# Up projection of a gated MLP with the tokens stationary, in thirds of 32, in four column tiles of TensorE

## The chip, the cores and the metric

The kernel runs on all 8 cores of one Trainium2 chip. The cores don't exchange data: each computes 64 of the 512 tokens of the output, and reads all weights of the second half of the layer for itself. The metric is the device time of the slowest core, in microseconds (us). A core has five engines that run on their own and meet at semaphores: TensorE (PE, with its weight loads as PEld), VectorE (DVE), ScalarE (ACT), GpSimd (POOL) and SyncE (SP), which here issues nearly all DMAs.

## The reference, cut to what matters

```python
D_MODEL = 1024; SEQ = 512; D_FF = 2816; FFN_CONV = 3
def conv_glu_ffn(xn, w_up, conv_ffn, w_down):
    h = causal_dwconv(xn @ w_up, conv_ffn)        # (512, 1024) @ (1024, 5632), then 3 taps along the tokens
    gate, up = jnp.split(h, 2, axis=-1)
    return (jax.nn.silu(gate) * up) @ w_down      # (512, 2816) @ (2816, 1024)

def reference(...):
    h = x
    h = h + hybrid_mixer(rmsnorm(h, norm1_g[l]), ...)   # three branches, merged by gates, then w_o
    h = h + conv_glu_ffn(rmsnorm(h, norm2_g[l]), w_up[l], conv_ffn[l], w_down[l])
    return rmsnorm(h, norm_f)
```

All is float32. The change is in `conv_glu_ffn` alone; the mixer ahead of it stays as it is.

## The kernel before

A core keeps a window of tokens that ends with its own 64. For the MLP it needs 66 of them (`ROWS`), since the convolution looks two tokens back.

**The residual and its factor.** After the last product with `w_o` (L506 to L508) VectorE adds the residual (`res`, L1703), TensorE turns it in two halves (`residual_turn`, L861), and VectorE writes it times the gain as `r32`: eight blocks of 128 channels, each 66 tokens wide, channels on the partitions (L1707). `r32` lacks the factor 1 / rms of each token; VectorE works that out meanwhile (`row_factor`), and TensorE makes a row of it (`factor_row`, L907), which ScalarE copies to `rf_row` (L1170).

**The up projection.** A hidden tile `kf` is one gate block and one up block of 128 hidden channels; there are 22. For each, `up_tile` runs 2 x 8 matmuls (L902): the weights 128x128 are stationary and the tokens move, 128 columns, of which 66 count. Two hidden tiles fill a PSUM bank of `acc` (four blocks), and make a group; there are 11 groups (`N_UP`). For each group VectorE copies 66 of each 128 columns times `rf_row` to `u_sb` (L1726), makes three products with the taps (L1721) and two sums (L1733, L1735); ScalarE takes tanh (L1175), and VectorE makes the hidden tiles of it (`hidden`, L1741, L1744). The two banks of `acc` take turns.

**The down projection.** For each hidden tile TensorE runs two matmuls (L926) with `hT` (128x64) stationary and 512 columns of the down weights moving. Their outputs lie on partitions 0 to 63 and 64 to 127 of one bank, so the two are column tiles of the array, 64 wide. After the last of them come the sum, the last norm and the store (L1753 to L1773, L1181 to L1186).

**The weights' way in.** All weights come in half groups of 1 MiB (128 partitions x 8 KiB), one DMA each, all issued by SP in one order. An up half holds one hidden tile. There are 22 up halves and 11 down halves. The ring has nine buffers (`ring`), and SP issues the fetch of an up half once TensorE has signalled the last matmul on the half that lay in its buffer, nine earlier (`fetch`, L417, a wait on `up_mm`). Eight of the down halves (`AHEAD`) have buffers of their own, `dn0` to `dn7`, and are issued in between (L440): one after each of the up halves 8, 10, 12, 14, 16, 18, 20 and 21 (`AHEAD_AFTER`). Ahead of the first of them SP issues two small copies of the residual (`res2`, 0.25 MiB in all, L439). The last three down halves go through the ring. TensorE waits for all eight ahead of the first down matmul.

Of the kernel before, what the change touches and what calls it, by code (L numbers as in the profile page):

```python
# [20 lines left out]
ALU = mybir.AluOpType  # L21
# [40 lines left out]
G_DN = G_UP + N_UP  # L62
# [30 lines left out]
AHEAD_AFTER = [2 * G_UP + j for j in (8, 10, 12, 14, 16, 18, 20, 21)]  # L93
# [22 lines left out]
C_ID, C_ONE, C_FOLD = 0, 1, 2  # L116
NCONST = 3
# [16 lines left out]
for _n, _w in (("g1", KT), ("g2", KT), ("conv_qkv", 3 * H * 4), ("conv_sc", H * 3), ("conv_ffn", KF * 2 * 3),  # L134
               ("gdn_norm", 1), ("a_log", H), ("dt_bias", H), ("fox_bias", H), ("valid", NT)):
    PRM[_n] = slice(_at, _at + _w)
    _at += _w
# [49 lines left out]
    "rt_mm": "four blocks of it turned", "r32_ok": "with the gain", "rfd_ok": "diagonal of 1 / rms", "rfr_mm": "row of it", "rfr_ok": "its copy",  # L187
    "up_mm": "gate and up block of a hidden tile", "uc0_ok": "two of the taps' products of a group", "ucp_ok": "the third (the bank is read)", "uc2_ok": "all three added",
    "uth_ok": "tanh of the gate / 2", "usg_ok": "2 silu(gate)", "hid_ok": "hidden blocks of a group", "ahead_in": "down weights landed that are fetched during the up projection",
# [5 lines left out]
def build(nc, xT, xres_d, consts, masks_d, amask_d, params, w_small, gf_d, wstream, out):  # L195
    ctx = ExitStack()
    with ctx:
# [3 lines left out]
        def overlay(*groups):  # L201
# [41 lines left out]
        (x_in, fk, fvt, mg, mg2, u_sb, rf_row, rf_diag, both) = overlay(  # L243
            [("x_in", [P, KT, T])],
            [("fk", [P, H, T]), ("fvt", [P, H, NT, P])],
            [("mg", [P, D]), ("mg2", [P, GRP]), ("u_sb", [P, 2, 4, ROWS]), ("rf_row", [P, ROWS]), ("rf_diag", [P, ROWS]),
# [98 lines left out]
        def complete(eng, a):  # L345
# [3 lines left out]
            elif a >= A_UP:  # L349
                eng.wait_ge(sig["up_mm"], 2 * (a - A_UP) + 2)  # L350
# [45 lines left out]
        def _(sp):  # L396
            def fetch(q):
# [18 lines left out]
                c = q % 2 * HALF_GRP  # L416
                sp.dma_start(ring[BUFFER[q]][:, :], wstream[q // 2, :, c:c + HALF_GRP]).then_inc(ring_in[BUFFER[q]], 16)  # L417
# [12 lines left out]
            for q in range(2, HALVES):  # L430
# [3 lines left out]
                if q in AHEAD_AFTER:  # L434
                    i = AHEAD_AFTER.index(q)
                    if i == 0:
# [4 lines left out]
                      .then_inc(sig["ahead_in"], 16)  # L441
# [32 lines left out]
        def _(pe):  # L474
# [414 lines left out]
            def up_tile(kf):  # L889

                a, q = A_UP + kf // 2, 2 * G_UP + kf
                if kf % 2 == 0:
                    bank_free(a)
# [11 lines left out]
            def factor_row():  # L905
                pe.wait_ge(sig["rfd_ok"], 1)
                pe.matmul(fb[2][:, 0:ROWS], ones[0:ROWS, :], rf_diag[0:ROWS, :], start=True, stop=True).then_inc(sig["rfr_mm"], 1)  # L907

            residual_turn(1)
            for kf in range(KF):  # L910
                up_tile(kf)
                if kf == 2:
                    factor_row()


            for k in range(KF):
                pe.wait_ge(sig["hid_ok"], k // 2 + 1)
# [3 lines left out]
                elif k == 0:  # L921
                    pe.wait_ge(sig["ahead_in"], 16 * AHEAD)
# [10 lines left out]
        def _(act):  # L933
# [236 lines left out]
            act.copy(rf_row[:, :], fb[2][:, 0:ROWS]).then_inc(sig["rfr_ok"], 1)  # L1170

            def u_tanh(g):
                act.wait_ge(sig["uc2_ok"], g + 1)
                gate = yc[:, g % 2, :, :].rearrange("p (j two) t -> p j two t", two=2)[:, :, 0, :]
# [713 lines left out]
```

## Time and profile before

| | us |
|---|---|
| device time, median of 3 runs | 411.11 (411.02 to 411.60) |
| the profiled execution: device time | 412.16 |
| its span on the slowest core, core 2 | 410.4 |
| spans of the eight cores | 407.3 to 410.4 |

| engine | busy us | share |
|---|---|---|
| PE | 388.1 | 95% |
| PEld | 309.6 | 75% |
| DVE | 250.6 | 61% |
| ACT | 157.1 | 38% |
| POOL | 128.9 | 31% |

The span is the time from the first to the last instruction of one core; around it lie 1.8 us that belong to the device time. The busy time of PE is modelled, as its matmuls are pipelined: a matmul's record is longer than the spacing of the matmuls. A float32 matmul leaves two records. In the page's 40 slices the row of the DMA reads 9 tenths or more in each slice from about 300 us to 380 us, at 337 to 349 GB/s.

### The profile page before, as it was taken

Reading aid. Unit: us, or ns where it says so; the run is one execution under the profiler, and the core shown is the slowest. Engines: PE = TensorE matmul, PEld = TensorE weight load, DVE = VectorE, ACT = ScalarE, POOL = GpSimd, SP = SyncE. Lnnn points to the kernel's source line nnn. Section 1 sums busy time; section 2 is a strip of 40 time slices with the busy share of each in tenths; the row PEclk is TensorE's granted clock in tenths of the full one; section 3 lists DMA queues with packets and bytes.
Section 4 is the critical chain, followed back from the end, with each engine's and each line's share of the span. In section 5 each row is a group of like instructions: output and inputs, shape, how many; then the busy total and the mean of one; then the engine's idle time right before and its main releaser. Section 6 shows DMA issues by size and latency. Waiting matters only on the chain.

```text
span 410.4 us, 6053 instructions; the slowest of 8 cores (407.3 to 410.4 us)
## 1 busy us (share of the span) xinstructions
PE 388.1 (95%) x2258; PEld 309.6 (75%) x2258; DVE 250.6 (61%) x551; ACT 157.1 (38%) x324; POOL 128.9 (31%) x118
## 2 busy tenths in 40 slices
PE   8799999798999999989999899999899999999993
PEld 3576888587888887867888778844469999999630
DVE  1779799886457554897749967264862543525303
ACT  3915544432363435765775677414320000000001
POOL 0110014135754254687996778300000000000000
PEclk9999899989999999999999999999999999999997
DMA  8993622023253132685448785698799999999300
GB/s 199 336 339 136 172 90 102 0 104 102 104 162 101 46 105 100 216 299 206 145 168 272 247 283 173 200 311 297 276 288 355 337 340 349 341 347 345 137 0 26
DMA packets 13338, 83.66 MB, mean 204 GB/s; under 512 B 1595, under 2 KB 1851, under 8 KB 3837
## 3 DMA queue, kind: packets, MB, share of 16 engines
q1 hardware_dynamic: 13229, 83.15, 60.3%
q8 instruction: 18, 0.29, 0.3%
q10 hardware_dynamic: 80, 0.13, 0.1%
q14 instruction: 11, 0.09, 0.1%
HBM read 82.75 MB, written 0.26 MB: 202 GB/s over the span
## 4 chain that ended last, share of the span: by engine, by line
PE 67%; DVE 17%; POOL 6%; ACT 4%; issue 3%; DMA 2%; SPq 0%; ACTq 0%; DVEq 0%; POOLq 0%
PE acc L902 19%; PE acc L530 5%; PE gb L926 5%; PE acc L506 4%; PE acc L507 4%; PE acc L508 4%; PE acc L476 4%; PE acc L478 4%; PE acc L477 3%; DVE w_l L1305 3%; POOL w_l L1193 3%; DVE cy L1357 3%; DMA x_in<-xT_in 2%; PE gb L676 2%; PE gb L693 2%
## 5 line engine op out<-in xcount | busy, mean ns | idle before, releaser
L941 ACT CAST w_h<-ring 128x512 fp32r<-128x512 f32 x136 | 81.6, 619 | 68.5 <-PE acc L478 36.1
L1193 POOL TENSOR_TENSOR w_l<-ring,w_h 128x512 fp32r<-128x512 f32 x51 | 72.6, 1431 | 44.4 <-ACT w_h L941 44.2
L1305 DVE TENSOR_TENSOR w_l<-ring,w_h 128x512 fp32r<-128x512 f32 x68 | 60.3, 896 | 29.4 <-ACT w_h L941 29.2
L902 PE MATMUL acc<-r,ring 128*128 128x128 f32 x576 | 65.5, 275 | 0.0
L902 PEld LDWEIGHTS acc<-r,ring 128*128 128x128 f32 x576 | 64.9, 192 | 0.0
L476 PE MATMUL acc<-xg_h,w_h 128*128 128x512 f32 x112 | 48.1, 430 | 0.0
L478 PE MATMUL acc<-xg_h,w_l 128*128 128x512 f32 x112 | 44.8, 400 | 0.0
L477 PE MATMUL acc<-xg_l,w_h 128*128 128x512 f32 x112 | 44.8, 400 | 0.0
L506 PE MATMUL acc<-w_h,xw_h 128*128 128x512 f32 x96 | 43.0, 447 | 1.0 <-DVE w_l L1305 0.6
L507 PE MATMUL acc<-w_l,xw_h 128*128 128x512 f32 x96 | 38.0, 396 | 0.0
L508 PE MATMUL acc<-w_h,xw_l 128*128 128x512 f32 x96 | 37.9, 395 | 0.0
L1726 DVE TENSOR_TENSOR u_sb<-acc,rf_row 128x264 f32<-128x264 f32 x11 | 4.8, 433 | 41.9 <-PE acc L902 34.2
L1261 POOL TENSOR_TENSOR olev<-lt,msk 128x256 f32<-128x256 f32 x24 | 21.1, 882 | 25.9 <-DVE lt L1468 21.0
L1175 ACT ACTIVATE yth<-yc 128x128 f32<-128x128 f32 x11 | 3.4, 310 | 67.0 <-DVE yc L1735 67.0
L478 PEld LDWEIGHTS acc<-xg_h,w_l 128*128 128x128 f32 x112 | 21.6, 193 | 5.0
L476 PEld LDWEIGHTS acc<-xg_h,w_h 128*128 128x128 f32 x112 | 21.9, 196 | 3.8 <-issue 0.2
L477 PEld LDWEIGHTS acc<-xg_l,w_h 128*128 128x128 f32 x112 | 21.9, 195 | 3.8 <-issue 0.2
L506 PEld LDWEIGHTS acc<-w_h,xw_h 128*128 128x128 f32 x96 | 18.2, 189 | 5.0 <-issue 1.0
L508 PEld LDWEIGHTS acc<-w_h,xw_l 128*128 128x128 f32 x96 | 18.0, 188 | 4.4
L507 PEld LDWEIGHTS acc<-w_l,xw_h 128*128 128x128 f32 x96 | 18.2, 189 | 3.4 <-issue 1.0
L1357 DVE SCALAR_TENSOR_TENSOR cy<-yq,prm,cy 128x511 f32<-128x511 f32 (+2 forms) x24 | 17.9, 748 | 1.4 <-ACT cy L989 0.8
L676 PEld LDWEIGHTS gb<-xi,olev 128*128 128x128 f32 x96 | 14.2, 190 | 4.8 <-issue 3.0
(307 smaller groups left out, 651.0 us busy)
## 6 DMA issues: line engine op xcount, KB each, us to landing
ring<-wstream_in SPq DMA_DIRECT2D x58, 1024.0 KB, 6.5
dn<-wstream_in SPq DMA_DIRECT2D x8, 1024.0 KB, 15.8
rows_ring<-wstream_in SPq DMA_DIRECT2D x5, 1024.0 KB, 6.7
xw_ring<-wstream_in SPq DMA_DIRECT2D x3, 1024.0 KB, 9.5
x_in<-xT_in SPq DMA_DIRECT2D x4, 512.0 KB, 9.6
ring<-wstream_in SPq DMA_DIRECT2D x2, 512.0 KB, 8.6
msk<-masks_in SPq DMA_DIRECT2D x1, 832.0 KB, 9.9
xres<-xres_in SPq DMA_DIRECT2D x1, 264.0 KB
```

Source lines behind the costliest of these rows:

```text
L476: pe.matmul(o, wh, xh, start=start, stop=False)
L477: pe.matmul(o, wh, xl, start=False, stop=False)
L478: return pe.matmul(o, wl, xh, start=False, stop=stop)
L506: pe.matmul(o, xh[:, k, :], h, start=k == 0, stop=False)
L507: pe.matmul(o, xh[:, k, :], l, start=False, stop=False)
L508: pe.matmul(o, xl[:, k, :], h, start=False, stop=k == KT - 1).then_inc(sig["w_used"], 1)
L676: mm = pe.matmul(gb[0][:, P * i:P * i + P], olev[lev % 2][:, i, :], interleaved(xi, lev, i), start=True, stop=True)
L902: mm = pe.matmul(acc[a % 2][:, c:c + P], w[:, at_w:at_w + P], r32[:, k * ROWS:k * ROWS + P], start=k == 0, stop=k == KT - 1)
L941: act.copy(high_of(p, hf), piece_raw(p, hf)).then_inc(sig["hi_ok"], 1)
L1193: pool.tensor_tensor(low_of(p, 1), piece_raw(p, 1), high_of(p, 1).bitcast(F32), ALU.subtract)\
L1305: dve.tensor_tensor(low_of(p, 0), piece_raw(p, 0), high_of(p, 0).bitcast(F32), ALU.subtract)\
L1357: return dve.scalar_tensor_tensor(out=y[:, back:n], in0=x[:, 0:n - back], scalar=tap, in1=y[:, back:n], op0=ALU.mult, op1=ALU.add)
```

## The change

The roles of the operands in the up projection are swapped. The tokens become stationary, 32 at a time: three thirds (`r`), tokens 0 to 31, 32 to 63 and 64 to 95, where 66 and up are neighbours' columns or padding that nobody reads. The weights move, in four streams that go to four column tiles of the array, 32 columns wide each; their outputs lie on partitions 0 to 31, 32 to 63, 64 to 95 and 96 to 127 of one bank, with one bank for each third. An up half is now a slice `k` of 128 input channels for a third of the hidden channels: 4 streams x 512 columns for the first two (`n` = 0, 1), 4 x 384 for the last (`UP_TILES`), which makes halves of 0.75 MiB. There are 24 of these, and 22 MiB as before.

After eight slices ScalarE copies the three banks to `ev`, times the factor of each token, now a column (`copy_out`). TensorE turns the blocks back, three transposes for a group (`up_turn`), and VectorE multiplies with the taps straight from the bank; its copy `u_sb` goes. The turns of a third stand behind slices 1 and 4 of the next third; those of the last stand among the down matmuls, at hidden tiles 4 and 10. The constants have one tile more, of 64 KiB. The down halves are issued after slices 15 to 19 and 21 to 23, and have two semaphores, for four each.

```diff
+UP_TILES = (4, 4, 3)
+G_DN = G_UP + KT * len(UP_TILES) // 2
...
-AHEAD_AFTER = [2 * G_UP + j for j in (8, 10, 12, 14, 16, 18, 20, 21)]
+AHEAD_AFTER = [2 * G_UP + j for j in (15, 16, 17, 18, 19, 21, 22, 23)]
...
-                eng.wait_ge(sig["up_mm"], 2 * (a - A_UP) + 2)
+                eng.wait_ge(sig["ut_mm"], a - A_UP + 1)
...
-                sp.dma_start(ring[BUFFER[q]][:, :], wstream[q // 2, :, c:c + HALF_GRP]).then_inc(ring_in[BUFFER[q]], 16)
+                c, n = q % 2 * HALF_GRP, HALF_GRP
+                if 2 * G_UP + 2 * KT <= q < 2 * G_DN:
+                    n = 4 * UP_TILES[2] * P
+                sp.dma_start(ring[BUFFER[q]][:, 0:n], wstream[q // 2, :, c:c + n]).then_inc(ring_in[BUFFER[q]], 16)
...
+            def up_slice(n, k):
+                q = 2 * G_UP + n * KT + k
+                cols = UP_TILES[n] * P
                 landed(pe, q)
                 w = ring[BUFFER[q]]
-                for j in range(2):
-                    c = (2 * (kf % 2) + j) * P
-                    for k in range(KT):
-                        if kf == 0 and j == 0 and k in (0, 3):
-                            pe.wait_ge(sig["r32_ok"], k // 3 + 1)
-                        at_w = (j * KT + k) * P
-                        mm = pe.matmul(acc[a % 2][:, c:c + P], w[:, at_w:at_w + P], r32[:, k * ROWS:k * ROWS + P], start=k == 0, stop=k == KT - 1)
+                if n == 0 and k in (0, 3):
+                    pe.wait_ge(sig["r32_ok"], k // 3 + 1)
+                for r in range(3):
+                    at_x = k * ROWS + 32 * r
+                    for j in range(4):
+                        mm = pe.matmul(up_banks(n)[r][32 * j:32 * j + 32, 0:cols], r32[:, at_x:at_x + 32],
+                                       w[:, j * cols:(j + 1) * cols], start=k == 0, stop=k == KT - 1)
                 mm.then_inc(sig["up_mm"], 1)
...
+            def up_turn(n, m):
+                a = A_UP + 4 * n + m
+                if m == 0:
+                    pe.wait_ge(sig["ev_ok"], 3 * n + 3)
+                if n == 0 and m == 0:
+                    pe.wait_ge(sig["rfr_ok"], 1)
+                bank_free(a)
+                for r in range(3):
+                    mm = pe.transpose(four(acc[a % 2])[:, :, 32 * r:32 * r + 32], ev[:, r, m * P:(m + 1) * P], ident)
+                mm.then_inc(sig["ut_mm"], 1)
...
-            for kf in range(KF):
-                up_tile(kf)
-                if kf == 2:
-                    factor_row()
+            for n in range(3):
+                for k in range(KT):
+                    up_slice(n, k)
+                    if n == 0 and k == 3:
+                        factor_columns()
+                    if n and k in (1, 4):
+                        for m in range(2):
+                            up_turn(n - 1, m + (2 if k == 4 else 0))
             for k in range(KF):
+                if k == 4:
+                    up_turn(2, 0)
+                    up_turn(2, 1)
+                if k == 10:
+                    up_turn(2, 2)
                 pe.wait_ge(sig["hid_ok"], k // 2 + 1)
...
-                elif k == 0:
-                    pe.wait_ge(sig["ahead_in"], 16 * AHEAD)
+                elif k % 8 == 0:
+                    pe.wait_ge(sig[f"ahead_in{k // 8}"], 64)
...
+            def copy_out(n):
+                cols = UP_TILES[n] * P
+                act.wait_ge(sig["up_mm"], KT * (n + 1))
+                if n:
+                    act.wait_ge(sig["ut_mm"], 4 * n)
+                for r in range(3):
+                    act.activation(ev[:, r, 0:cols], (gb if n == 1 else fb)[r][:, 0:cols], ACT.Copy, scale=rf_col[:, r:r + 1])\
+                       .then_inc(sig["ev_ok"], 1)
...
+            for n in range(3):
+                copy_out(n)
+                for m in range(UP_TILES[n]):
+                    u_tanh(4 * n + m)
...
-                dve.tensor_tensor(u, four(acc[(A_UP + g) % 2])[:, :, 0:ROWS],
-                                  rf_row[:, :].unsqueeze(1).broadcast_to([P, 4, ROWS]), ALU.mult).then_inc(acc_free[(A_UP + g) % 2], 1)
-                read_out(dve, A_UP + g)
                 product(y, 2)
                 product(ytap[:, 0, :, :], 1).then_inc(sig["uc0_ok"], 1)
-                product(ytap[:, 1, :, :], 0).then_inc(sig["ucp_ok"], 1)
+                product(ytap[:, 1, :, :], 0).then_inc(acc_free[(A_UP + g) % 2], 1)
```

## Rows read from the trace of the kernel before

**Rows 1.** The cores: span and mean granted clock of TensorE.
```profile
core 2: 410.4 us, clock 0.985
core 3: 407.8 us, clock 0.997
```

**Rows 2.** The chain that ended last, in order of time: start us, us, what.
```profile
294.74 0.44 PE fb L729 x4
...
304.97 10.84 PE acc L902 x96
315.81 0.17 PE fb L907 x2
315.98 67.94 PE acc L902 x608
383.92 19.06 PE gb L926 x88
...
403.07 0.70 DVE res L1753
```

**Rows 3.** Windows of the up stage: busy of each engine, PEclk, DMA share, GB/s.
```profile
305.00:310.00 5.00, 5.00 (x46) 5.00 (x46) 3.04 (x17) 0.20 (x2) 0.00 (x0) 1.00 0.96 323
310.00:384.50 74.50, 74.50 (x666) 74.07 (x667) 29.19 (x82) 3.31 (x11) 0.00 (x0) 1.00 0.98 341
```

**Rows 4.** Three weight DMAs: half 8, `dn7`, the last; issue, then time to landing.
```profile
L417 SPq DMA_DIRECT2D ring<-wstream_in x1: 328/328/328, 299.9 to 299.9; - x1
DMA to landing us min/median/max: 11.0/11.0/11.0
...
L440 SPq DMA_DIRECT2D dn<-wstream_in x1: 653/653/653, 352.2 to 352.2; - x1
DMA to landing us min/median/max: 23.3/23.3/23.3
...
L417 SPq DMA_DIRECT2D ring<-wstream_in x1: 328/328/328, 362.5 to 362.5; - x1
DMA to landing us min/median/max: 22.0/22.0/22.0
```

**Rows 5.** Timeline of the down stage, weight loads of two tiles; then its matmuls' group.
```profile
384.33 0.14 PEld L926 LDWEIGHTS gb<-dn,hT 128*64 128x64 f32 x2 [0.29 <-issue]
384.76 0.14 PEld L926 LDWEIGHTS gb<-dn,hT 128*64 128x64 f32 x2 [0.28 <-issue]
...
L926 PE MATMUL gb<-dn,hT 128*64 128x512 f32 x64 | 14.0, 594 | 0.0
```

**Rows 6.** Groups by shape: a copy of a bank by ScalarE; count | busy us, mean ns.
```profile
L1035 ACT ACTIVATE qtok<-acc,col 128x512 f32<-128x512 f32 x2 | 1.4, 684 | 0.0
```

**Rows 7.** Timeline of one group on VectorE and ScalarE: start us, us, what.
```profile
383.96 0.43 DVE L1726 TENSOR_TENSOR u_sb<-acc,rf_row 128x264 f32<-128x264 f32 x1 [3.79 <-PE acc L902]
...
386.35 0.31 ACT L1175 ACTIVATE yth<-yc 128x128 f32<-128x128 f32 x1 [6.84 <-DVE yc L1735]
...
387.02 0.29 DVE L1744 SCALAR_TENSOR_TENSOR hT<-ysg,yc 128x128 f32<-128x128 f32 x1
```

**Rows 8.** Timeline of TensorE around its longest idle time before the up stage.
```profile
78.05 0.39 PE L478 MATMUL acc<-xg_h,w_l 128*128 128x512 f32 x1
80.60 1.75 PE L646 MATMUL gb<-kb,kv 128*128 128x128 f32 x8 [2.17 <-DVE kb L1445]
```

**Rows 9.** Windows behind it, columns as in rows 3.
```profile
80.00:81.00 1.00, 0.40 (x3) 0.40 (x4) 1.00 (x2) 1.00 (x4) 0.00 (x0) 1.00 0.00 0
81.00:82.00 1.00, 1.00 (x8) 1.00 (x7) 0.82 (x3) 0.79 (x2) 0.00 (x0) 0.50 0.00 0
83.00:84.00 1.00, 1.00 (x4) 0.81 (x3) 0.94 (x3) 0.00 (x0) 0.00 (x0) 0.50 0.70 139
84.00:85.00 1.00, 1.00 (x5) 0.81 (x4) 0.96 (x2) 0.00 (x0) 0.95 (x1) 0.80 0.93 352
```

**Rows 10.** Windows of the start, columns as in rows 3.
```profile
5.00:10.00 5.00, 4.85 (x11) 1.83 (x9) 1.49 (x3) 1.95 (x3) 0.00 (x0) 1.00 1.00 283
10.00:15.00 5.00, 3.55 (x13) 2.31 (x14) 3.67 (x6) 3.81 (x7) 0.00 (x0) 1.00 1.01 330
```

More of the change, by code:

```diff
@@ L186 @@
     "rsq_ok": "sum of its squares", "rf_ok": "1 / rms of the residual",
-    "rt_mm": "four blocks of it turned", "r32_ok": "with the gain", "rfd_ok": "diagonal of 1 / rms", "rfr_mm": "row of it", "rfr_ok": "its copy",
-    "up_mm": "gate and up block of a hidden tile", "uc0_ok": "two of the taps' products of a group", "ucp_ok": "the third (the bank is read)", "uc2_ok": "all three added",
-    "uth_ok": "tanh of the gate / 2", "usg_ok": "2 silu(gate)", "hid_ok": "hidden blocks of a group", "ahead_in": "down weights landed that are fetched during the up projection",
+    "rt_mm": "four blocks of it turned", "r32_ok": "with the gain", "rfd_ok": "1 / rms by thirds of the tokens", "rfr_mm": "repeated for the four column tiles", "rfr_ok": "its copy",
+    "up_mm": "a slice of the contraction of a third of the up projection", "ev_ok": "a third of the tokens of it copied out, by 1 / rms", "ut_mm": "two gate and two up tiles turned",
+    "uc0_ok": "two of the taps' products of a group", "uc2_ok": "all three added",
+    "uth_ok": "tanh of the gate / 2", "usg_ok": "2 silu(gate)", "hid_ok": "hidden blocks of a group", "ahead_in0": "first four halves landed of the down weights fetched during the up projection", "ahead_in1": "the next four",
     "dn_mm": "a hidden tile's part of the down projection", "y_ok": "output before the norm", "fold_mm": "sums of squares of both halves added",
@@ L433, in _ @@
                 fetch(q)
-                if q in AHEAD_AFTER:
-                    i = AHEAD_AFTER.index(q)
+                for i, after in enumerate(AHEAD_AFTER):
+                    if after != q:
+                        continue
                     if i == 0:
@@ L1798, in columns, with tap_columns, group_taps @@
         return v.reshape(-1, P).T
-    def tap_columns(v, kinds):
+    def tap_columns(v):
         n = v.shape[0]
-        return v.reshape(n, kinds, -1, P).transpose(3, 2, 1, 0).reshape(P, -1)
+        return v.reshape(n, -1, P).transpose(2, 1, 0).reshape(P, -1)
+    first = [sum(UP_TILES[:n]) * 2 for n in range(3)]
+    slots = [first[n] + i * UP_TILES[n] + m for n in range(3) for m in range(UP_TILES[n]) for i in range(2)]
+    def group_taps(v):
+        v = v.reshape(3, 2, KF, P)[:, :, slots].reshape(3, 2, N_UP, 2, P)
+        return v.transpose(4, 2, 1, 3, 0).reshape(P, -1)
     w_in = w_in[0]
@@ L1823 @@
     groups += [moving(part(w_o[0], n, GRP)) for n in range(2)]
-    up = w_up[0].reshape(KT, P, 2, KF, P).transpose(1, 3, 2, 0, 4).reshape(P, KF // 2, KT * GRP)
-    groups += [up[:, n] for n in range(N_UP)]
+    up = w_up[0].reshape(KT, P, 2, KF, P)
+    halves_up = []
+    for n, nt in enumerate(UP_TILES):
+        w = up[:, :, :, first[n]:first[n] + 2 * nt].reshape(KT, P, -1)
+        halves_up += [np.concatenate([w[k], np.zeros((P, KT * GRP // 2 - w.shape[2]), w.dtype)], axis=1) for k in range(KT)]
+    groups += [np.concatenate(halves_up[2 * n:2 * n + 2], axis=1) for n in range(len(halves_up) // 2)]
+    down = w_down[0].reshape(KF, P, D)[slots].reshape(FF, D)
     for m in range(N_DN):
-        w = w_down[0][m * KD * P:(m + 1) * KD * P]
+        w = down[m * KD * P:(m + 1) * KD * P]
         g = moving(w)
@@ L1837 @@
     consts[:, C_ONE] = 1.0
+    consts[:, C_THIRD] = row % 32 == colm % 32
     masks = np.zeros((P, NMASK, P), np.float32)
```

53 lines of the change are left out of this document (23 added, 30 removed).

## The prediction

> **What bounds the kernel now.** I read the cores first [rows 1]: core 2 is the slowest at 410.4 us. Its clock is granted nearly whole, so nothing in the end stage needs a correction. The chain of waits in order of time [rows 2] then gives the whole end of the run as one piece of TensorE after another. The up matmuls run from 304.97 to 383.92 (10.84 + 0.17 + 67.94 = 78.95 us), the down matmuls for 19.06 us to 402.98, and from there to the last instruction there are 410.4 - 403.0 = 7.4 us of norm and store, which the change leaves alone. No wait of TensorE for a weight stands in that chain. The windows [rows 3] show the second limit right beside the first. From 305 to 384.5 the DMA share is 0.96 to 0.98 at 323 to 341 GB/s, while PE is full. So the up stage has two limits that are nearly equal, and taking work from TensorE alone runs into the other.
>
> The landings say how near that is [rows 4]. Up half 8 lands at 299.9 + 11.0 = 310.9. The last weight DMA of all lands at 362.5 + 22.0 = 384.5. Between them come up halves 9 to 21 (13 MiB), eight `dn` halves, three more down halves, and the 0.25 MiB of `res2`: 24.25 MiB in 73.6 us, or 3.035 us per MiB. The order is that of issue: `dn7` lands at 352.2 + 23.3 = 375.5, and the three halves issued after it take 9.0 us more, 3.0 each.
>
> **TensorE's part.** A 128x128 weight tile costs now 78.78 us / 352 matmuls = 0.224 us. After the change a slice is 3 thirds x 4 streams x 512 columns. The price of a stream is in the down stage [rows 5]: two loads for two 64-wide column tiles every 0.43 us (384.33, 384.76), and two records to a float32 matmul, so two matmuls of 512 columns on two column tiles take 0.858 us together. One record by itself is 594 ns long, and the whole stage is 44 matmuls in 19.06 us = 22 x 0.858 + 0.19. So the two streams run at once, each as fast as if alone. Whether four do, no row shows. From both sides: four at once, 0.858 us for four; no more than two at once, 1.716. I take four at once, since going from one stream to two cost nothing. A slice is then 3 x 0.858 = 2.57 us, a slice of 384 columns 1.93, and the stage 16 x 2.57 + 8 x 1.93 = 56.6 us for TensorE alone, 22 less than now.
>
> The turns come on top. Four transposes of 128x128 take 0.44 us (L729) [rows 2], so three cost 0.33 us. Eight such groups stand in the up stage (2.6 us), three among the down matmuls (1.0 us). The factor's small matmul stays (0.17, as now).
>
> With TensorE alone the up stage would end at 304.97 + 56.6 + 2.6 + 0.2 = 364.4.
>
> **The DMA's part.** Nothing changes up to half 8, which has landed by 310.9. Slices 0 to 7 end at 304.97 + 8 x 2.57 + 0.2 = 325.7, slices 8 to 15 with four turns at 347.6; their weights land 3.035 us apart up to slice 15 at 310.9 + 7 x 3.035 = 332.1, always 11 us or more ahead. The fetch of slice 9 can be issued when slice 0 is done, at 307.6, before half 8 has landed, and each later one 2.57 us after the other, faster than the transfers. So the DMAs stay full, and a total that is the same 33 MiB ends again at about 384.5. What counts is the order. After slice 15 come `res2` and `dn0`, slice 16, `dn1`, slice 17, and so on. Ahead of slice 23, the last, there are then 7 halves (9 to 15), 8 of 0.75 (16 to 23, 6 MiB), `dn0` to `dn6`, and 0.25: 20.25 MiB. It lands at 310.9 + 20.25 x 3.035 = 372.4. By the same count slice 18 lands at 348.8, 19 at 354.1, 20 at 359.4, 21 at 361.7, 22 at 367.0.
>
> TensorE reaches slice 16 at 347.6, slice 18 (after two turns) at 352.2, 19 at 354.1, and from there it waits: for slice 20 some 3.3 us, for 22 some 3, for 23 some 3.5. This is the new wait in the place of the work removed. It ends the up stage at 372.4 + 1.93 = 374.3, 9.6 us earlier than now instead of 19.6. The bounds of this term: halves of 6 KiB a partition could move as slowly as the DMAs at the start, 283 GB/s against 341 [rows 3, 10]; for 6 MiB that adds 18.2 x (341/283 - 1) = 3.7 us. The nearest row is that of the 8 KiB rows, so I take nothing. At the other end lies 364.4, if the waits weren't there.
>
> **Behind the up stage.** The down matmuls take the same 19.06 us. They now hold three groups of turns on the path, 1.0 us. The array changes between 32-wide, 128-wide and 64-wide tiles. Rows 2 and 5 bound a change: at 383.92 the array goes from 128-wide to 64-wide tiles, and the stage is 0.19 us longer than its 22 x 0.858. Two places with two changes each cost 0 to 0.8 us; I take 0.4. The Trainium skill (TensorEngine Tiling (Array Packing), Key Properties) says that changing the tiling mode drains TensorE; by that rule the four changes come to the upper 0.8 us, if the 0.19 is such a drain.
>
> What feeds these turns is hidden. Copying a bank takes ScalarE 0.68 us [rows 6], so three of them end at 374.3 + 2.1 = 376.4, while TensorE is at hidden tiles 0 to 3 until 374.3 + 3.4 = 377.7. A group costs VectorE and ScalarE now 387.31 - 383.96 = 3.35 us [rows 7], and 2.9 without `u_sb` (0.43). So groups 8 and 9 are ready at about 381 and 384.5, and wanted at hidden tiles 16 and 18 (389 and up); group 10, turned at 384.1, at about 387.5, wanted at 393. In the up stage groups 0 to 3 (turned from 330.8 to 340) are done by 345, before the copies of the second third. Without the DMA's wait groups 6 and 7 would be the tight ones: turned at 356, their tanh would hold up `copy_out(2)` to about 362, still before 364.4. SP's waits lie ahead of the DMAs they guard by 10 us and more from slice 15 on. `dn4` to `dn7`, wanted at hidden tile 8 (381.2), have landed by 375.4, and the last down half (384.5) is wanted at tile 20 (392).
>
> **The clock.** In the trace 2.2 us of idle TensorE [rows 8] were followed by half clock (1.2 GHz for 2.4) from about 81 to 84.4 [rows 9], 1.7 us of work lost. The new waits of 3 to 3.5 us are longer than that. A fall during them costs nothing while TensorE waits anyway. It costs where it covers slice 23 and the first down matmuls: 0 to two such stretches, 3.4 us. I take half of one, 0.9. The Trainium skill (TensorE: Matmul & The Clock Gate, HAM oscillation) tells of a kernel whose every tile waited for a DMA and then ran at half clock; by that rule slice 23 runs cold, and the sum is 1 to 2.5 us higher than mine.
>
> The new constant tile is 64 KiB in a stretch where the DMAs are full at 330 GB/s [rows 10]: 0 to 0.2 us, I take 0.1.
>
> **The sum.** End of the up stage 374.3 + down 19.06 + turns 1.0 + tile changes 0.4 + clock 0.9 + constant 0.1 = 395.8, against 402.98: 7.2 us less. The profiled execution gives 412.16 - 7.2 = 405.0; it was 1.05 above the median of the runs, and I set the change against the median: 411.1 - 7.2 = **403.9 us**.
>
> **Rivals.**
> *Two streams at once, not four.* It works at L902's place, in every slice: four streams of float32 want twice what any row shows to be read from the ring at once. A slice costs 5.15 us, the stage 113.2 + 2.8 = 116.0 and ends at 421.0, then 20.5 us: 441.5, which is 38.5 later, 449.6 us. It decides from the point where the up stage ends after 402.98 - 20.5 = 382.5, that is where a slice costs over (77.5 - 2.8) / 22 = 3.4 us instead of 2.57, or 3.0 streams at once. For it: no row with four. Against: two streams showed no cost at all. 7 in 100.
>
> *Four streams, but not at four times the rate.* At a slice of 3.35 us the up stage takes 73.7 + 2.8 and ends at 381.5, behind the transfers, and the time is 411.1 - 1.0 = 410.1. A middle of this kind gets 10 in 100. The Trainium skill (TensorE: Matmul & The Clock Gate, Measured speedup vs the span model) has 3.07 times for four row tiles in place of 4, which by an estimate from that page is just this slice; it is one burst there and a stream of 200 here.
>
> *The down fetches don't hold the last up slices back.* Then TensorE's 364.4 counts, the waits and the 0.9 go, and the time is 9.9 + 0.9 less than my sum, 393.1. For it speaks no row; against it the order of the landings [rows 4]. 4 in 100.
>
> *Something late in the new chain* (ScalarE's copies, a bank, a wait of TensorE for a turn) that eats the 7 us, with a result at 411 to 416: 5 in 100. The change does what it says in all cases; it isn't a question of values.
>
> **The numbers.** The forecast holds 74 in 100, with a range of its own from 401.5 (no clock loss, no tile changes, some DMA rate gained) to 408 (both clock stretches, or slow 6 KiB rows). The range of 8 in 10 goes from 401 to 410, to take in a part of the second rival. Faster by over 0.2% (0.8 us, about what a measurement of this kernel can tell from none): 74 + 4 + 6 of the middle case = 84; within: 2; slower: 7 + 5 and 2 of the middle = 14.
>
> **What would show it.** Right: loads and matmuls of the first slices at 2.57 us a slice (12 matmuls, 24 records); the DMA share still 0.98 from 310 to 384, the last landing near 384; TensorE idle before slices 20, 22 and 23, released by the ring's DMA, with a fall of the clock behind it; the last up matmul at 374; down 20.5 us. Wrong: a slice of 3.4 us or over, a wait of TensorE for `ev` or for a bank of `acc` in the chain, or the last up slice landing well before 372.

## The result, and the profile after

The changed kernel takes **413.88 us** (median of 6 runs, 413.70 to 414.54) against 411.26 of the kernel before on the same chip: a ratio of 1.0051, with a 95% interval from 1.0035 to 1.0067. I had forecast 403.9 in a range from 401 to 410. It is slower by half a per cent where I had expected 1.8% less, so sign and size were both wrong. Each kernel has a second, slower state, in which the cores of one die show a lower clock: ratios with an interval leave such executions out, and in the first set below, whose rows have no interval, all executions of the kernel before were in it.

The cores, and the chain of waits in order of time on the slowest (start us, us, what), beside [rows 1, 2]:

```profile
core 6: 411.9 us, clock 0.979
...
305.50 10.44 PE fb L909 x96
315.94 0.32 PE acc L927 x2
316.25 10.44 PE fb L909 x96
326.69 5.15 PE gb L909 x48
331.84 0.80 PE acc L922 x6
332.65 7.86 PE gb L909 x72
340.51 0.81 PE acc L922 x6
341.31 7.23 PE gb L909 x65
348.55 31.49 DMA ring<-wstream_in
380.04 0.04 issue
380.08 3.11 PE fb L909 x24
383.19 4.26 PE gb L955 x16
387.45 0.81 PE acc L922 x6
388.25 5.30 PE gb L955 x24
393.56 0.48 PE acc L922 x3
394.04 10.47 PE gb L955 x48
...
404.60 0.70 DVE res L1788
```

L909 is the new up matmul, L922 the turns, L955 the down matmul. The chain is of another kind than before. Its longest piece is no longer TensorE: it is the DMA of slice 23, issued at 348.55 and landed at 380.04. TensorE then runs one slice and goes to the down stage at 383.19, where the kernel before did so at 383.92: 0.73 us earlier, though its up stage began 0.53 later. The down stage, with three groups of turns in it, ends at 404.51 instead of 402.98.

The weight loads of the first slice (timeline: start us, us, what) answer [rows 5]:

```profile
307.18 0.13 PEld L909 LDWEIGHTS fb<-ring,r 128*32 128x32 f32 x4 [0.30 <-issue]
307.61 0.13 PEld L909 LDWEIGHTS fb<-ring,r 128*32 128x32 f32 x4 [0.30 <-issue]
```

Four loads now stand where two did, at the same spacing of 0.43 us: four streams run at once at no cost. Four slices take 10.44 us, 2.61 each.

Slice 15 and slice 23: issue, and time to landing (one line of code in a stretch that holds one DMA), beside [rows 4]:

```profile
L422 SPq DMA_DIRECT2D ring<-wstream_in x1: 328/328/328, 324.2 to 324.2; - x1
DMA to landing us min/median/max: 11.4/11.4/11.4
...
L422 SPq DMA_DIRECT2D ring<-wstream_in x1: 2079/2079/2079, 348.5 to 348.5; - x1
DMA to landing us min/median/max: 31.5/31.5/31.5
```

Slice 15 lands at 335.6 (forecast 332.1), slice 23 at 380.0 (forecast 372.4). The windows (busy of PE, PEld, DVE, ACT, POOL, then PEclk, DMA share, GB/s), beside [rows 3]:

```profile
311.00:336.00 25.00, 25.00 (x232) 7.88 (x228) 3.20 (x10) 2.32 (x5) 0.00 (x0) 1.00 0.99 327
336.00:380.00 44.00, 32.30 (x302) 10.84 (x294) 15.86 (x47) 4.01 (x10) 0.00 (x0) 0.92 1.00 326
```

The DMAs are busy all the time and move 326 GB/s instead of 341: full queues at a lower rate. That is only half of the delay. In both kernels the same 20.25 MiB lie, in the order of issue, between the landing of half 8 and that of the last up half. The first line below is the kernel before over that time, the other two are the changed kernel:

```profile
311.00:372.60 61.60, 61.60 (x555) 61.60 (x554) 25.43 (x71) 3.00 (x10) 0.00 (x0) 1.00 1.00 346
311.00:380.00 69.00, 57.30 (x530) 18.72 (x522) 19.05 (x56) 6.33 (x15) 0.00 (x0) 0.95 0.99 326
380.00:391.90 11.90, 11.82 (x64) 4.00 (x66) 3.49 (x11) 1.84 (x4) 0.00 (x0) 0.86 0.67 240
```

The kernel before moved 346 x 61.6 = 21.3 MB, or 20.3 MiB, just the bytes of that order. The changed kernel moved 326 x 69.0 = 22.5 MB, or 21.5 MiB: when slice 23 landed, 1.2 MiB of the transfers issued behind it had been moved already. At 346 GB/s those take 3.6 us, and all 22.5 MB take 65.0 us instead of 69.0. So of the 7.4 us between the two, some 3.6 come from transfers that got ahead and 4.0 from the lower rate. Behind 380 us the DMA share is 0.67, as if a part of the 16 engines had run ahead and were done with the last transfers early; no view shows the engines one by one.

TensorE at its last waits, in the timeline:

```profile
368.55 2.14 PE L909 MATMUL fb<-ring,r 128*32 128x384 f32 x24
373.61 3.46 PE L909 MATMUL fb<-rows_ring,r 128*32 128x384 f32 x24 [2.91 <-DMA rows_ring<-wstream_in]
380.08 3.11 PE L909 MATMUL fb<-ring,r 128*32 128x384 f32 x24 [3.02 <-DMA ring<-wstream_in]
```

Slices 22 and 23 take 3.5 and 3.1 us where slice 21 takes 2.1, with waits of 3 us ahead of each: the clock has fallen. It is granted at 0.73 from 372 to 377 us and at 0.67 from 380.0 to 383.2.

### The profile page after: what moved, and what is told of

It is laid out like the page before. It is cut to its first block, busy times and chain, and to the rows that moved or that the text cites. A ratio compares the mean times of both kernels' runs of the same rounds, so it can differ in the third digit from the quotient of the medians.

```text
span 411.9 us, 5860 instructions; the slowest of 8 cores (407.2 to 411.9 us)
## 1 busy us (share of the span) xinstructions
PE 375.7 (91%) x2163; PEld 251.4 (61%) x2163; DVE 245.0 (59%) x540; ACT 162.5 (39%) x333; POOL 128.3 (31%) x118
## 4 chain that ended last, share of the span: by engine, by line
PE 58%; DVE 18%; DMA 10%; POOL 6%; ACT 3%; issue 3%; SPq 1%; ACTq 0%; DVEq 0%; POOLq 0%
DMA ring<-wstream_in 8%; PE fb L909 6%; PE gb L909 5%; PE acc L536 5%; PE gb L955 5%; PE acc L512 4%; PE acc L513 4%; PE acc L514 4%; DVE w_l L1345 3%; PE acc L482 3%; DVE cy L1397 3%; PE acc L483 3%; PE acc L484 3%; POOL w_l L1233 3%; DMA x_in<-xT_in 3%
## 5 line engine op out<-in xcount | busy, mean ns | idle before, releaser
L909 PE MATMUL fb<-ring,r 128*32 128x512 f32 (+1 forms) x288 | 31.3, 582 | 8.9 <-DMA ring<-wstream_in 8.9
L1761 DVE TENSOR_TENSOR yc<-acc,prm 128x256 f32<-128x256 f32 x11 | 4.6, 421 | 56.6 <-PE acc L922 56.6
L909 PEld LDWEIGHTS fb<-ring,r 128*32 128x32 f32 x288 | 9.2, 115 | 28.8 <-issue 16.6
L484 PEld LDWEIGHTS acc<-xg_h,w_l 128*128 128x128 f32 x112 | 21.3, 190 | 4.9
L1214 ACT ACTIVATE yth<-yc 128x128 f32<-128x128 f32 x11 | 3.4, 310 | 47.7 <-DVE yc L1770 47.7
L909 PE MATMUL gb<-ring,r 128*32 128x512 f32 x168 | 18.6, 593 | 0.0
```

What stands on the lines that cost most here:

```text
L484: return pe.matmul(o, wl, xh, start=False, stop=stop)
L909: mm = pe.matmul(up_banks(n)[r][32 * j:32 * j + 32, 0:cols], r32[:, at_x:at_x + 32], w[:, j * cols:(j + 1) * cols], start=k == 0, stop=k = ...
```

## The experiments

They ran in four sets, each on its own chip, and each kernel is compared with the kernel before on the chip of its set. The chips differ a good deal: that kernel took 433.4 us on the first, 412.1 on the second, 424.7 on the third, 412.6 on the fourth. On the first and the third the clock granted in the dense up stage is 0.81 to 0.89 (315 to 345 us, by core), and TensorE counts for more there. The changed kernel itself ran on neither of these two. Medians of all executions, in us; the ratio is to the kernel before, with its interval where one was worked out.

| set | kernel | us | ratio |
|---|---|---|---|
| 1 | late_down | 417.97 | 0.964 |
| 1 | old_order | 419.14 | 0.967 |
| 1 | full_rows | 422.81 | 0.976 |
| 1 | before_late | 432.50 | 0.998 |
| 2 | after_again | 413.66 | 1.0043 (1.0022 to 1.0064) |
| 2 | late_down_again | 405.20 | 0.9828 (0.9796 to 0.9859) |
| 2 | warm | 412.69 | 1.0003 (0.9971 to 1.0035) |
| 2 | light_pe | 412.87 | 1.0012 (0.9987 to 1.0036) |
| 3 | late_each | 408.49 | 0.9619 (0.9592 to 0.9646) |
| 3 | full_rows_again | 418.42 | 0.9851 (0.9821 to 0.9882) |
| 3 | old_order_again | 415.59 | 0.9793 (0.9769 to 0.9818) |
| 3 | spread | 416.41 | 0.9820 (0.9785 to 0.9855) |
| 4 | late_each_again | 402.63 | 0.9765 (0.9718 to 0.9811) |
| 4 | late_down_third | 406.36 | 0.9856 (0.9815 to 0.9897) |
| 4 | block | 416.42 | 1.0097 (1.0067 to 1.0128) |
| 4 | old_order_third | 416.88 | 1.0091 (1.0062 to 1.0120) |

Where a rate is called the mean of the eight cores, it is worked out from the GB/s of the same stretch on each core, in one execution of each kernel.

### The changed kernel once more

No edit; it gives the second set its reference.

> The changed kernel as it is, for its place beside the other kernels of this set on the same chip. On a chip that grants the clock whole in the up stage: 1.005 of the kernel before, as measured, with slices of 2.6 us. On one that grants 0.81 there (as in the set before this, where a slice took 3.19 us and the kernel before 433 us), TensorE's 22 us count fully, the transfers are no longer the limit, and the ratio is about 0.965.

1.0043, as in the first measurement. On its slowest core slice 23 lands at 378.9 and takes 4.07 us, at a granted clock of 0.50.

### All down halves last (late_down, late_down_again, late_down_third)

```diff
-AHEAD_AFTER = [2 * G_UP + j for j in (15, 16, 17, 18, 19, 21, 22, 23)]
+AHEAD_AFTER = [2 * G_UP + 23] * AHEAD
```

> The changed kernel with all eight down halves issued behind the last up slice (23), nothing else altered. Theory A (the down halves ahead of the last up slices hold TensorE back, the transfers as a whole are the limit): the last up slice lands about 20 us earlier, near 357 to 360, the up stage ends by TensorE's own work near 365, and the down matmuls then follow the landings; the last weight lands near 392 as in the changed kernel and the down stage ends 2 to 3 us behind it, near 394 instead of 404.5: 403 to 404 us. Rival B (what costs is the rate and the clock, the order hardly matters): within 2 us of 413.9.

> All down halves behind the last up slice, once more, now beside the changed kernel. Theory A (the seven down halves ahead of slice 23 hold TensorE back): where the clock is whole, the last up slice lands near 357 us, the up stage ends near 365 and the time is about 10 us under the changed kernel. Where it is 0.81, both are limited by TensorE until slice 20 or so, and it is 0 to 4 us under it. Rival B: no difference on either.

> All down halves last, two semaphores, beside the kernel with eight: 0.983 of the kernel before where the clock is whole (as in the set before last); above the kernel with eight semaphores by 4 us if the wait for four halves at once costs, by nothing if it doesn't.

On the two chips with whole clock 0.983 and 0.986, 8.5 us under the changed kernel in the second set. The first theory holds and its rival falls. Slice 23 lands at 354.2 instead of 378.9, TensorE never waits for an up slice, and the wait has gone to the down stage: 0.6 us ahead of hidden tile 0 and 3.8 ahead of tile 8. The chain of late_down_again:

```profile
352.32 26.55 DMA dn<-wstream_in
379.00 3.68 PE gb L955 x8
382.68 0.83 PE acc L922 x3
383.51 11.27 PE gb L955 x48
394.88 0.70 DVE res L1788
```

On the first chip, where slices took 3.19 us (12.74 for four in old_order's chain), it took 418.0 us against 433.4 of the kernel before. That gap is of the whole change together with the late order, and has no interval.

### A semaphore for each down half (late_each, late_each_again)

In the chain above hidden tile 8 waits for `dn7`, the last of four halves that share a semaphore. This kernel keeps all down halves last and gives each of the eight its own semaphore.

```diff
-AHEAD_AFTER = [2 * G_UP + j for j in (15, 16, 17, 18, 19, 21, 22, 23)]
+AHEAD_AFTER = [2 * G_UP + 23] * AHEAD
...
+        ahead_in = [(s, 32) for s in xin + first_in] + [(sig[f"ahead_in{j}"], 16) for j in range(2)]
...
-                      .then_inc(sig[f"ahead_in{i // 4}"], 16)
+                      .then_inc(ahead_in[i][0], 16)
...
-                elif k % 8 == 0:
-                    pe.wait_ge(sig[f"ahead_in{k // 8}"], 64)
+                elif k % 2 == 0:
+                    pe.wait_ge(*ahead_in[i])
```

> All down halves behind the last up slice, and a semaphore for each of the eight down halves instead of two for four each, so that the down matmuls follow the landings one by one. In the kernel with two semaphores hidden tile 8 waited for dn7 (378.9 us) though dn4 had landed at 369.9, and the down stage ended at 394.9. If that wait is the limit: the down stage ends with the last landing, 387.6 plus two hidden tiles and the sum, near 390: 400 to 401 us. If the chain of groups, turns and copies limits: 404 to 405.

> All down halves last, a semaphore for each of the eight, once more: on a chip that grants the clock whole. If hidden tile 8's wait for dn7 was the limit of the kernel with two semaphores (405.2 us there), this one ends its down stage 2 to 3 us behind the last landing (387.6 there), near 390, and takes 400 to 401 us, 4 us under the next kernel. If not: the same as the next kernel.

402.63 us, 3.7 less than with two semaphores on the same chip, and 0.9765 of the kernel before: it beats both kernels of the case. I had said 400 to 401 and 4 us. In the third set, where slices take 3 us, it took 408.5, so my 400 to 401 missed there. Its timeline on TensorE at the end shows what bounds it now:

```profile
385.03 1.94 PE L956 MATMUL gb<-ring,hT 128*64 128x512 f32 x8 [1.68 <-DMA ring<-wstream_in]
388.17 1.94 PE L956 MATMUL gb<-xw_ring,hT 128*64 128x512 f32 x8 [1.21 <-DMA xw_ring<-wstream_in]
390.61 1.94 PE L956 MATMUL gb<-ring,hT 128*64 128x512 f32 x8 [0.49 <-DMA ring<-wstream_in]
```

Each of the last three halves is used as it lands. The stage ends with the last landing and one half's work, 1.94 us. What is left in it lies in the transfers: their rate, their bytes, and when the last one lands.

### The old order of the down halves (old_order, old_order_again, old_order_third)

```diff
-AHEAD_AFTER = [2 * G_UP + j for j in (15, 16, 17, 18, 19, 21, 22, 23)]
+AHEAD_AFTER = [2 * G_UP + j for j in (8, 10, 12, 14, 16, 18, 20, 21)]
```

> The changed kernel with the down halves issued where the kernel before issued them (after slices 8, 10, ..., 20, 21). Theory A: all eight instead of seven lie ahead of the last up slice, so it lands 3 us later and the time is about 3 us more, 417. On the rate from 311 to 336 us: if the order of the fetches (up halves one after the other, a deeper queue) took the rate from 349 to 327 GB/s, this kernel has 340 or more there; if TensorE's four streams or anything else of the new up stage did, it stays near 327.

> The changed kernel with the down halves issued as in the kernel before, on a chip where the transfers are the limit. If the run of up halves one after the other (9 to 15) is what took the DMAs from 338 to 325 GB/s between 311 and 336 us, this kernel is back at 337 or more there, and ends its transfers 2 to 3 us earlier; slice 23 then lands at the time of the changed kernel or up to 1 us later in spite of one more half ahead of it. If the order doesn't matter: 325 GB/s, and 3 us slower than the changed kernel.

> The changed kernel with the old order of the down halves, where the clock is whole. On the third chip its DMAs moved 339 GB/s from 311 to 336 us where three kernels with the new order moved 314 to 322 on the slowest core. If that is the order: 337 or more here too, against 325 in the changed kernel. If it was that chip's slower TensorE (slices of 3 us): 325.

In the fourth set 1.0091, about 2 us more than the ratio of the changed kernel would give (1.0043 to 1.0051), with intervals that just touch; 3 were expected. The rate is the finding. From 311 to 336 us, as the mean of the eight cores, it is 338 GB/s here and 342 in the third set. The kernels with the changed kernel's order in that stretch have 317 to 327: 319 and 317 in the fourth set (block, late_down_third), 327 and 322 in the third (full_rows_again, spread), 325 and 323 for the changed kernel itself. The kernel before has 337. So a run of up halves one after the other moves 3 to 6% less than up and down halves by turns, on both kinds of chip. The gain does not last: from 336 to 376 us this order has 327 GB/s in the fourth set (block has 327 too) and 332 in the third (spread has 337), and as the mean of the cores its last weight DMA lands at 389.9 us in the third set, as spread's does. The 2 to 3 us that I expected the transfers to end earlier there did not come. Core 2 of this kernel and core 4 of late_down_third, both slowest of their eight and of one set:

```profile
311.00:336.00 25.00, 25.00 (x236) 7.89 (x232) 2.47 (x8) 2.31 (x5) 0.00 (x0) 1.00 0.99 335
```

```profile
311.00:336.00 25.00, 25.00 (x236) 7.88 (x232) 2.42 (x8) 2.31 (x5) 0.00 (x0) 1.00 0.97 317
```

TensorE does the same work in both, and the share is nearly full in both.

### Whole rows in the last third (full_rows, full_rows_again)

```diff
-                    n = 4 * UP_TILES[2] * P
+                    n = HALF_GRP
```

> The changed kernel with whole 1 MiB halves fetched in the last third too (8 KiB rows, a quarter of them unused), so 2 MiB more. If a 6 KiB row takes the DMAs as long as an 8 KiB row: no change, within 1 us of 413.9. If the bytes count alone: 1.75 MiB more ahead of slice 23's last bytes, 2 MiB by its end, so 6 us more, 420. In between, the share tells how much of the 7.6 us by which slice 23 landed late is the smaller rows.

> Whole 1 MiB halves in the last third (2 MiB more), now on a chip where the transfers are the limit. In the set on the other chip its last 19 halves took 3.04 us each, and in the changed kernel the mix of 1 and 0.75 MiB took 56.2 us for 17 MiB, which leaves 2.85 us for a half of 0.75 MiB. If a 6 KiB row among 8 KiB rows costs nearly an 8 KiB row: slice 23 lands within 2 us of the changed kernel's, 0 to 2 us slower than it. If the bytes count: 6 us slower.

2 MiB more cost 2.0 us beside spread in the same set (418.42 against 416.41), where the bytes alone would cost 6. Spread, described below, stands in for the changed kernel, which this set lacks. From slice 15's landing to slice 23's it takes 47.7 us for 15.25 MiB on the slowest core, 3.13 a MiB; spread takes 44.6 for 13.25. At 3.13 for the whole halves, a half of 0.75 MiB took 2.74 us, 88% of the time for 75% of the bytes. The windows of full_rows_again and of spread:

```profile
336.00:376.00 40.00, 36.28 (x324) 12.32 (x316) 17.76 (x53) 4.01 (x10) 0.00 (x0) 0.89 1.00 347
```

```profile
336.00:376.00 40.00, 38.93 (x336) 13.28 (x332) 18.48 (x54) 4.32 (x11) 0.00 (x0) 0.83 1.00 340
```

As means of the eight cores it is 345 against 337 GB/s, and 333 for the changed kernel. That is 2% of rate. The larger part is again in transfers that get ahead: counted as for the changed kernel, 1.1 MiB of later transfers have been moved when slice 23 lands in spread and 0.6 in full_rows_again (means of the cores). So the 2.74 us are a time between landings, and the bytes themselves move faster than it says.

### All down halves in one block (block)

```diff
-AHEAD_AFTER = [2 * G_UP + j for j in (15, 16, 17, 18, 19, 21, 22, 23)]
+AHEAD_AFTER = [2 * G_UP + 15] * AHEAD
```

> The changed kernel with all eight down halves in one block behind slice 15, so that the last eight slices (6 KiB rows) follow one another. In the kernel with the down halves last such a run of eight took 18.9 us, 2.36 each; mixed one by one with down halves they took the transfers 2.7 to 2.85 each. If mixing the two row sizes costs: slice 23 lands at 311 + 24.5 + 8.25 x 3.0 + 18.9 = 379, 1 us earlier than in the changed kernel though there is one more half ahead of it. If a 0.75 MiB half costs 2.8 us in any order: 382 to 383, and the time is 2 to 3 us more than the changed kernel's.

1.0097. `dn7` and slice 23 of this kernel, issue and time to landing:

```profile
L446 SPq DMA_DIRECT2D dn<-wstream_in x1: 852/852/852, 331.0 to 331.0; - x1
DMA to landing us min/median/max: 31.0/31.0/31.0
...
L422 SPq DMA_DIRECT2D ring<-wstream_in x1: 2104/2104/2104, 353.6 to 353.6; - x1
DMA to landing us min/median/max: 30.8/30.8/30.8
```

The eight slices of 6 KiB rows follow one another from 362.0 to 384.4: 2.80 us each, as when mixed (2.74). As means of the eight cores they take 2.65 here, 2.57 in late_down_again and 2.68 in late_down_third, and 2.68 when mixed (spread, at full_rows_again's price for the whole halves). So the mix isn't it; the 2.36 of late_down_again's slowest core, which spoke for it, was among the lowest of its kind. But this kernel does not show that short rows lower the rate by themselves, as its eight slices are a run of up halves too: from 363 to 383 us they move 321 GB/s, and this kernel's own run of up halves with 8 KiB rows has 319 (means of the cores). The chain of this kernel's slowest core also gives the end without a fall of the clock:

```profile
384.46 2.14 PE fb L909 x24
386.61 3.58 PE gb L955 x16
390.19 0.81 PE acc L922 x6
391.00 5.30 PE gb L955 x24
396.30 0.48 PE acc L922 x3
396.77 10.47 PE gb L955 x48
```

Slice 23 is 2.14 us here and the down stage 20.64, against 3.11 and 21.32 in the changed kernel: the fall cost that one 0.97 + 0.68, or 1.6 us. The granted clock during block's slice 23 is 1.00.

### Other weight halves in the same memory rows (spread)

```diff
+                g = q // 2
+                if 2 * G_UP <= q < 2 * G_DN:
+                    g, c = G_UP + (q - 2 * G_UP) % 12, (q - 2 * G_UP) // 12 * HALF_GRP
-    groups += [np.concatenate(halves_up[2 * n:2 * n + 2], axis=1) for n in range(len(halves_up) // 2)]
+    groups += [np.concatenate([halves_up[n], halves_up[n + 12]], axis=1) for n in range(len(halves_up) // 2)]
```

> The changed kernel with the up halves laid out in memory so that two that are fetched one after the other don't share rows of 16 KiB (half n lies beside half n + 12), with nothing else altered. If neighbours in the same rows slow each other in the memory, the rate from 311 to 336 us goes from 325 to about 338 GB/s and slice 23 lands 2 us or more earlier. If not, all is within 1 us of the changed kernel.

322 GB/s from 311 to 336 us as the mean of the cores, and 24.2 us from slice 8's landing to slice 15's against 24.6 in the changed kernel. full_rows_again, of the same set and with the same order but without the new layout, has 327 GB/s. Neighbours in the same rows of memory are not the cause.

### Fewer up matmuls (light_pe)

```diff
-                for r in range(3):
+                for r in range(1 if k else 3):
...
-                                       w[:, j * cols:(j + 1) * cols], start=k == 0, stop=k == KT - 1)
+                                       w[:, j * cols:(j + 1) * cols], start=k == 0, stop=k == KT - 1 or r > 0)
```

It leaves out two of three thirds of the tokens in seven of eight slices, so a part of the output is not computed.

> The changed kernel with two of the three thirds of the tokens left out of the up matmuls in all slices but the first of each third of the hidden channels (part of the output is not computed), so that TensorE reads a third as much from the ring; the fetches and their order stay. If TensorE's four streams slow the DMAs' writes, the rate from 311 to 336 us goes back from 327 to about 345 GB/s and slice 23 lands 3 to 4 us earlier. If the rate has another cause (the 6 KiB rows, the memory), it stays at 325 to 330 and slice 23 lands within 1.5 us of where it does in the changed kernel.

Its time is 0.3% under the changed kernel's, within the two intervals, though TensorE has 58% fewer up matmuls (10 of 24 thirds are left): the transfers alone set the time of the up stage. The window of its slowest core:

```profile
311.00:336.00 25.00, 16.23 (x116) 4.54 (x116) 9.53 (x28) 3.24 (x8) 0.00 (x0) 0.86 1.00 320
```

As the mean of the cores it is 329 GB/s against 323 in the changed kernel of this set, and slice 23 lands at 380.5, as the mean of the cores at 377.0 for 377.1. TensorE's streams are not what slows the DMAs, or not by more than that. The fetches are issued earlier here: at 314 us seven halves were in flight and at 320 nine, where the changed kernel has three at both. So a shallow queue isn't the cause either, or at most of those 6 GB/s.

### Work for TensorE in the waits (warm)

```diff
+                    if n == 2 and k in (4, 6, 7):
+                        for _ in range(2):
+                            pe.matmul(gb[2][:, :], ident, r32[:, 0:GRP], start=True, stop=True)
```

> The changed kernel with two more float32 matmuls (128x512, into a bank nobody reads) ahead of each of slices 20, 22 and 23, where TensorE waits for its weights by 3 us and more; 1.7 us of work in each wait. If the fall of the clock in the waits costs what I read from the profile (slice 23 at 3.11 instead of 1.93 us, and 0.8 us in the first down matmuls), slice 23 takes 1.93 and the time is 1.5 to 2 us less. If the clock there is the limit of the chip and no matter of idleness, no change, or up to 1 us more.

1.0 us less than the changed kernel as medians, 0.4%, with intervals that overlap (1.0022 to 1.0064 and 0.9971 to 1.0035), so the time by itself shows no gain. The granted clock of the slowest cores, first of the changed kernel, then of warm:

```profile
360.00:380.00 20.00, 12.64 (x98) 4.10 (x94) 4.76 (x14) 0.62 (x2) 0.00 (x0) 0.67 0.98 326
380.00:390.00 10.00, 10.00 (x54) 3.28 (x48) 2.14 (x6) 1.83 (x4) 0.00 (x0) 0.81 0.67 238
```

```profile
360.00:380.00 20.00, 15.09 (x113) 5.14 (x111) 4.76 (x14) 0.62 (x2) 0.00 (x0) 0.94 0.99 336
380.00:390.00 10.00, 10.00 (x54) 3.41 (x46) 4.18 (x12) 2.06 (x5) 0.00 (x0) 0.95 0.62 224
```

The clock stays up for most of the stretch, but slice 23 still took 3.60 us after a last wait of 2.4. In these two executions, then, the clock follows TensorE's idle time. The 1.5 to 2 us that I had expected weren't had back.

### The kernel before with later down halves (before_late)

```diff
-AHEAD_AFTER = [2 * G_UP + j for j in (8, 10, 12, 14, 16, 18, 20, 21)]
+AHEAD_AFTER = [2 * G_UP + j for j in (14, 15, 16, 17, 18, 19, 20, 21)]
```

> The kernel before with its down halves issued after up halves 14 to 21 instead of 8 to 21; tiles as they were. TensorE is the limit there and its up halves land earlier, so the time is the same within 0.5 us by both theories. The rate of the DMAs from 311 to 336 us tells the causes of the lower rate apart: near 345 GB/s if the four streams of TensorE lower it, near 327 if a run of up halves one after the other does.

432.5 against 433.4 us, without an interval: as expected, no difference that can be told. It was to tell the causes of the lower rate apart too, and failed in that. From 311 to 336 us its DMA share is 0.77 at 249 GB/s, as means of the cores, so the queues were not full: the up halves waited for buffers that TensorE still read.

## Why the prediction was wrong, step by step

**TensorE's part was right.** Four streams at once at no cost: 2.61 us a slice for the forecast 2.57; turns 0.8 us for two groups, for 0.66. The first two rivals, fewer streams at once, fall with it.

**The order of the transfers was right.** Slice 23 waits behind seven down halves; late_down takes them away, and its slice lands 25 us earlier. TensorE waits ahead of the last slices, as said, and the down halves' place is the cause: the third rival falls.

**The step that failed is the DMA term,** "20.25 x 3.035". It took two things of the kernel before for constants: the rate, which I had only for another order and another length of rows, and that a transfer lands when the bytes issued up to its end have been moved, and no others. Slice 23 landed 7.6 us late, and the whole forecast gain of 7.2 was in this term. The windows from 311 to 380 us split the delay: 4.0 us are the lower rate, and 3.6 are the 1.2 MiB of later transfers that were moved before slice 23 had landed. On the eight cores these are 0.8 to 1.6 MiB, and -0.2 to 0.3 in the kernel before. A sign that I had named for being right, a last landing near 384, failed with the term: it came at 391.9.

By stretches, the 7 MiB from slice 8's landing at 311.0 took 24.6 us instead of 21.2, and the next 13.25 MiB 44.4 instead of 40.2. The first 3.4 us had no bound at all. The halves there are of the same size and shape as before, and only their order is new. At 327 GB/s, 7.7 MiB were moved in those 24.6 us, so some 2 of the 3.4 us are bytes of later transfers (up to 0.25 MiB of them `res2`) and the rest is rate. The 4.2 us of the second stretch lie just over the bound that I had worked out, "3.7 us" for the short rows, and I set it at nothing, by the row of 8 KiB rows. By the landings a short half takes 2.74 and 2.80 us on the slowest cores of full_rows_again's comparison and of block, and 2.57 to 2.68 as means of the cores, instead of 2.28: that is 2.3 to 4.2 us for eight. That a run of up halves has a lower rate than up and down halves by turns is shown by old_order; why, and why later transfers get ahead, is not.

**The clock** was a term of 0.9 us, and 1.6 came: 0.97 in slice 23 and 0.68 in the down stage, by block's chain. The direction was right, the size too small. Of the Trainium skill (TensorE: Matmul & The Clock Gate, HAM oscillation) I had said that by its rule slice 23 runs cold and the sum is 1 to 2.5 us higher than mine; this trace agrees that it runs slow, at a granted clock of 0.67, but the sum is only 0.7 us higher than mine by it. In the changed kernel of the second set the same slice ran at 0.50 and took 4.07 us.

**The tile changes** came as said or slightly over. In block's chain the turns take 1.29 us for the 0.99 of nine transposes, and the down matmuls 19.35 for 18.87; 0.78 in all, of which the kernel before has 0.19. That is 0.6 us for four changes, 0.15 each if all of it is theirs, where I took 0.4 of 0 to 0.8. By the Trainium skill (TensorEngine Tiling (Array Packing), Key Properties) a change of the tiling mode drains TensorE. The trace agrees in so far as each change costs something; that it is a drain it doesn't show.

**The start** of the chain's up stage was 0.53 us later than in the run that I had summed against; the constant's 0.1 can't be told from that.

In sum: 395.8 forecast for the end of the down stage, + 0.5 for the start, + 7.1 for the landing of slice 23 after it, + 1.2 for slice 23 itself (3.15 for 1.93, of which 0.2 stand in block too, at whole clock), - 0.1 for the rest, is 404.5.

**The chances.** The range ended at 410, as I gave the likeliest case 74 in 100 and its upper end, 408, only one slow term at a time. The measured time lies where my last rival put it (411 to 416, 5 in 100), though not by its mechanism. The rival on the other side should have been this one: the transfers were the new bound by my own sum, 10 us behind TensorE alone, and 12% on the 61.5 us up to slice 23 takes the 7.2 us of gain; 69.0 us, just that, were measured.

**What stays open** is why later transfers get ahead in the changed kernel and hardly in the kernel before, and why up halves one after the other move 3 to 6% less than up and down halves by turns. For the second: not the neighbours in memory rows (spread), not TensorE's reading (light_pe), and hardly the depth of the queue (light_pe). How the eight cores meet in the memory wasn't tried, nor was a view by DMA engine for the first.

## What to carry to other kernels

When a change takes work from an engine that runs beside full DMAs, write down which transfer ends the stage and what is queued ahead of it; then give its landing a range of some 12% for a new order and new rows (69.0 us came for 61.5), and see if the sign survives. A landing tells when a transfer ended, and the GB/s of the stretch what was moved by then: compare both before calling a late landing a lower rate. The order of the fetches was worth 8.5 us here and a semaphore for each transfer 3.7 more, while the engine's 22 us by themselves were worth nothing. Less work for TensorE gains on a chip that grants 0.81 what it doesn't on one that grants 1.0 (old_order: 0.979 on the third chip, 1.009 on the fourth): compare on both.

## What the runs showed of the hardware

Four column tiles of 32 with float32 streams of 512 columns run at once: 0.43 us for four records of half a matmul each, as for two tiles. By the landings on the slowest cores a half with 6 KiB rows takes 88% of the time of one with 8 KiB rows, for 75% of the bytes; the rate of the stretch is only 2% lower (337 for 345 GB/s). With full queues a transfer can land while 1.2 MiB of later ones have been moved already. SP's issue of a DMA takes 0.33 us with few in flight, but up to 7.3 us once some 30 us of transfers are queued; the DMA share from 336 to 380 us was 1.00 all the same. The clock granted in the dense up stage was 1.00 in three of the five sets of measurements and 0.81 to 0.89 in the other two, where the kernel before took 12 and 21 us more. A change of the tile mode costs TensorE 0.15 us, if all that the down stage is longer by is theirs.
